# A gathered expert layer: the last unit's first V rows land in the U slots, and the last sums leave in four parts

## The edit

V gathers 240 to 243, the first four of the last unit, land in the four U slots. GpSimd issues them right after V gather 235, ahead of 236 to 239; each waits for the dot of one of the last four U gathers. The remaining 12 V gathers of that unit keep the ring of 8, where each moves up by four places: 244 to 247 follow group 232 to 235, 248 to 251 follow group 236 to 239, and 252 to 255 follow group 244 to 247. TensorE counts `summed` after each of the four banks of the very last group, VectorE adds each bank (512 columns) by itself, and each is stored by a DMA of its own.

```diff
+        V_IN_U = PK * (UNITS - 1)
+        def v_ring(n):
+            return n if n < V_IN_U else n - U_RING
+        def v_group_in(r):
+            return (r if r < V_IN_U else r + U_RING) // 4
+        def v_slot(n):
+            if V_IN_U <= n < V_IN_U + U_RING:
+                return u_slots[:, n - V_IN_U, :]
+            return v_slots[:, v_ring(n) % V_RING, :]
+        def v_landing(n):
+            if V_IN_U <= n < V_IN_U + U_RING:
+                return u_landed[n - V_IN_U], (PK * UNITS // U_RING + 1) * 16
+            return v_landed[v_ring(n) % V_RING], (v_ring(n) // V_RING + 1) * 16
...
-            for t in range(NT):
-                sp.wait_ge(merged, 2 * (t + 1))
-                sp.dma_start(out[0, t * P:(t + 1) * P, :], x1[:, t, :]).then_inc(stored, 16)
-            sp.wait_ge(stored, 16 * NT)
+            sp.wait_ge(merged, 2)
+            sp.dma_start(out[0, 0:P, :], x1[:, 0, :]).then_inc(stored, 16)
+            for c in range(4):
+                cols = slice(c * BANK, (c + 1) * BANK)
+                sp.wait_ge(merged, 2 + c + 1)
+                sp.dma_start(out[0, P:2 * P, cols], x1[:, 1, cols]).then_inc(stored, 16)
+            sp.wait_ge(stored, 16 * 5)
...
+                if V_IN_U <= n < V_IN_U + U_RING:
+                    pool.wait_ge(u_free, PK * UNITS - U_RING + n - V_IN_U + 1)
                     pool.sem_inc(pool_passed, 1)
-                pool.indirect_dma_start(v_slots[:, n % V_RING, :], None, peer_v[0],
+                elif n >= V_RING:
+                    pool.wait_ge(v_free, v_group_in(v_ring(n) - V_RING) + 1)
+                    pool.sem_inc(pool_passed, 1)
+                pool.indirect_dma_start(v_slot(n), None, peer_v[0],
...
-                gather_v(n // PK, n % PK)
+                if n == V_IN_U - 4:
+                    pool.wait_ge(v_ids, UNITS)
+                    for i in range(U_RING):
+                        gather_v(V_IN_U + i)
+                if not V_IN_U <= n < V_IN_U + U_RING:
+                    gather_v(n)
...
+            def merge_last():
+                for c in range(4):
+                    dve.wait_ge(summed, c + 1)
+                    cols = x1[:, 1, c * BANK:(c + 1) * BANK]
+                    dve.tensor_tensor(cols, cols, (small, pair_d)[c // 2][:, c % 2, :], ALU.add).then_inc(merged, 1)
...
-                        pe.wait_ge(v_landed[(n + g) % V_RING], ((n + g) // V_RING + 1) * 16)
+                        pe.wait_ge(*v_landing(n + g))
...
-                                            v_slots[:, (n + g) % V_RING, c * BANK:(c + 1) * BANK],
+                                            v_slot(n + g)[:, c * BANK:(c + 1) * BANK],
                                             start=h == 0 and q == 0, stop=h == PH - 1 and q == 3)
-                    ins.then_inc(v_free, 1)
+                        if n == PK * UNITS - 4:
+                            ins.then_inc(summed, 1)
+                    if n < PK * UNITS - 4:
+                        ins.then_inc(v_free, 1)
```

More of the change, by code:

```diff
@@ L378, in hybrid_block @@
         merged = sem("merged")
+        summed = sem("summed")
         stored = sem("stored")
@@ L636, in gather_u, with gather_v @@
                                         ).then_inc(u_landed[n % U_RING], 16)
[L638 to L642, removed]
+            def gather_v(n):
+                u, m = n // PK, n % PK
+                if V_IN_U <= n < V_IN_U + U_RING:
+                    pool.wait_ge(u_free, PK * UNITS - U_RING + n - V_IN_U + 1)
                     pool.sem_inc(pool_passed, 1)
-                pool.indirect_dma_start(v_slots[:, n % V_RING, :], None, peer_v[0],
+                elif n >= V_RING:
+                    pool.wait_ge(v_free, v_group_in(v_ring(n) - V_RING) + 1)
+                    pool.sem_inc(pool_passed, 1)
+                pool.indirect_dma_start(v_slot(n), None, peer_v[0],
                                         bass.IndirectOffsetOnAxis(ap=v_eid[:, u, m // 4, m % 4:m % 4 + 1], axis=0)
-                                        ).then_inc(v_landed[n % V_RING], 16)
+                                        ).then_inc(v_landing(n)[0], 16)
             pool.wait_ge(w_used, n_pq)
@@ L1452, in weights_of, with merge_first @@
                                   .broadcast_to([P, PK, GROUP]), ALU.mult).then_inc(weighed, 1)
[L1454 to L1458, removed]
+            def merge_first():
+                dve.wait_ge(v_free, 4 * PH)
+                for i, ps in enumerate((A, B)):
+                    cols = x1[:, 0, i * 2 * BANK:(i + 1) * 2 * BANK]
                     dve.tensor_tensor(cols, cols, ps[:, :, :].rearrange("p b n -> p (b n)"),
                                       ALU.add).then_inc(merged, 1)
+            def merge_last():
[3 more added lines that the diff above has]
+                    dve.tensor_tensor(cols, cols, (small, pair_d)[c // 2][:, c % 2, :], ALU.add).then_inc(merged, 1)
             def next_tick():
@@ L1530, in _ @@
                 if u == PH + 2:
-                    merge(0)
+                    merge_first()
             weights_of(UNITS - 1)
-            merge(1)
+            merge_last()
         @block.tensor
```

## What the kernel has to compute

```python
def block(args):
    hb, eb, gb = args
    u = peer_u[eb]
    act = jax.nn.gelu(jnp.einsum('bthkd,btd->bthk', u, hb), approximate=False)
    vv = peer_v[eb]
    return jnp.einsum('bthk,bthkd->btd', gb * act, vv)
...
x = x + peer_ffn(rms_norm(x, g_norm2), w_peer_q, peer_keys, peer_u, peer_v)
```

## Where the time went without the edit

| what | value |
|---|---|
| time, median of 3 runs | 2666.01 us (2665.3 to 2668.18) |
| profiled execution: its own time / its span | 2667.7 us / 2666.1 us |
| busy share of the span: TensorE, VectorE, ScalarE, GpSimd | 63%, 61%, 32%, 23% |
| moved by the DMA engines, slices 23 to 39 of the 40 (page, part 2) | 420 GB/s in each |
| the same, slice 40 | 295 GB/s |
| chain that ended last: its largest share | DMA of U rows 34% |

### Its profile

How to read it: one execution, slowest core, us unless ns; L and a number is a source line. 1 busy time by engine, 2 the same in 40 slices (tenths; PEclk the granted TensorE clock), 3 DMA queues, 4 the chain that set the end, 5 groups by cost and what they waited for, 6 DMA issues and landing times.

```text
span 2666.1 us, 29457 instructions
## 1 busy us (share of the span) xinstructions
PE 1690.1 (63%) x9753; PEld 1262.6 (47%) x9753; DVE 1621.8 (61%) x2476; ACT 866.5 (32%) x1738; POOL 620.9 (23%) x617
## 2 busy tenths in 40 slices
PE   7899999999999999999941232232232222223225
PEld 6798888888888988878940000000000000000001
DVE  5887637766766766675777666566544444444440
ACT  4466445545555554445432222201200000000000
POOL 1000000001001001040115444433443333333332
PEclk9799999999999999999976666666656666666567
DMA  5244555655565556566669999999999999999997
GB/s 179 80 150 142 169 172 187 198 189 176 178 197 182 171 181 202 167 215 195 246 233 370 420 420 420 420 420 420 420 420 420 420 420 420 420 420 420 420 420 295
DMA packets 210988, 774.26 MB, mean 290 GB/s; under 512 B 18920, under 2 KB 54112, under 8 KB 143456
## 3 DMA queue, kind: packets, MB, share of 16 engines
q0 software_dynamic: 75584, 549.49, 50.1%
q1 hardware_dynamic: 134832, 223.61, 26.4%
q10 hardware_dynamic: 496, 0.23, 0.0%
HBM read 771.09 MB, written 2.16 MB: 290 GB/s over the span
## 4 chain that ended last, share of the span: by engine, by line
PE 43%; DMA 37%; DVE 11%; issue 6%; POOL 2%; ACT 1%; DVEq 0%; POOLq 0%; ACTq 0%; SPq 0%
DMA u_slots<-in_peer_u_dram,eid 34%; PE accA L1561 5%; PE accA L1563 5%; PE accA L1562 5%; DVE u_slots L1429 4%; PE accB L1561 4%; PE accB L1563 4%; PE accB L1562 4%; PE accB L1553 2%; PE accB L1554 2%; PE accB L1555 2%; DMA v_slots<-in_peer_v_dram,v_eid 2%; PE small L1571 1%; DVE w_lo L1010 1%; PE pair_d L1553 1%
## 5 line engine op out<-in xcount | busy, mean ns | idle before, releaser
L1429 DVE CUSTOM_DVE_ANT_0 u_slots<-u_slots,h 128x2048 f32<-128x2048 f32 x256 | 586.5, 2292 | 534.6 <-DMA u_slots<-in_peer_u_dram,eid 534.6
L1010 DVE TENSOR_TENSOR w_lo<-w_raw,w_hi 128x1024 fp32r<-128x1024 f32 (+1 forms) x420 | 523.3, 1256 | 293.0 <-ACT w_hi L678 291.6
L678 ACT ACTIVATE w_hi<-w_raw 128x1024 fp32r<-128x1024 f32 (+1 forms) x420 | 442.1, 1057 | 423.3 <-PE accB L1563 139.8
L634 POOL DMA_INDIRECT u_slots<-in_peer_u_dram,eid x256 | 251.1, 981 | 821.8 <-DVE dots L1429 568.7
L1888 PE MATMUL accA<-v_slots,weight 128*32 128x512 f32 x512 | 114.2, 1041 | 505.5 <-DMA v_slots<-in_peer_v_dram,v_eid 505.5
L983 ACT ACTIVATE gelu_s<-dots 32x4 f32<-32x4 f32 x256 | 52.9, 207 | 1037.6 <-DVE dots L1429 1034.9
L1888 PE MATMUL small<-v_slots,weight 128*32 128x512 f32 x512 | 112.4, 1025 | 414.0 <-DMA v_slots<-in_peer_v_dram,v_eid 414.0
L644 POOL DMA_INDIRECT v_slots<-in_peer_v_dram,v_eid x256 | 268.7, 1050 | 122.2 <-issue 90.1
L1888 PEld LDWEIGHTS accA<-v_slots,weight 128*32 128x32 f32 x512 | 21.8, 158 | 574.0 <-issue 574.0
L1888 PEld LDWEIGHTS small<-v_slots,weight 128*32 128x32 f32 x512 | 21.4, 155 | 482.3 <-issue 482.3
L1553 PE MATMUL accB<-act_hi,w_hi 128*128 128x256 f32 x512 | 145.1, 283 | 1.8 <-ACT ya L844 1.1
(11 more groups left out here) (365 smaller groups left out, 3737.7 us busy)
## 6 DMA issues: line engine op xcount, KB each, us to landing
w_raw<-in_w_in_dram SPq DMA_DIRECT2D x168, 512.0 KB, 3.6
w_raw<-in_w_in_dram SPq DMA_DIRECT2D x128, 256.0 KB, 3.1
w_raw<-in_w_o_ssm_dram SPq DMA_DIRECT2D x64, 512.0 KB, 3.9
w_raw<-in_w_o_attn_dram SPq DMA_DIRECT2D x32, 512.0 KB, 4.2
w_raw<-in_w_out_dram SPq DMA_DIRECT2D x32, 512.0 KB, 4.3
w_raw<-in_w_peer_q_dram SPq DMA_DIRECT2D x32, 512.0 KB, 4.5
cum_row<-cum_dram POOLq DMA_DIRECT2D x8, 1024.0 KB, 7.5
w_raw<-in_w_uq_dram SPq DMA_DIRECT2D x8, 512.0 KB, 5.9
```

The costliest lines, as they stand in the source:

```text
L634: pool.indirect_dma_start(u_slots[:, n % U_RING, :], None, peer_u[0], bass.IndirectOffsetOnAxis(ap=eid[:, u, k:k + 1], axis=0)).then_inc(u ...
L678: act.activation(w_hi[:, slot, :, 0:w], w_raw[:, slot, :, 0:w], ACT.Copy).then_inc(hi_split, 1)
L1010: dve.tensor_tensor(w_lo[:, slot, :, 0:w], w_raw[:, slot, :, 0:w], w_hi[:, slot, :, 0:w].bitcast(F32), ALU.subtract).then_inc(lo_split, 1)
L1429: dve.tensor_tensor_reduce(slot, slot, h2[:, u // PH, :], 1.0, 0.0, ALU.mult, ALU.add, dots[:, u % 2, k:k + 1]).then_inc(u_free, 1)
```

## On the chip

New time over old: 0.998, so close to no change.

| | before | changed |
|---|---|---|
| time, median of 20 runs each | 2667.56 us (2664.22 to 2672.27) | 2661.74 us (2658.37 to 2665.20) |
| ratio to before, 95% interval | | 0.998 (0.9973 to 0.9987) |
| profiled execution: its own time / its span | 2667.7 / 2666.1 us | 2663.76 / 2661.2 us |

The kernel became faster by 5.8 us by the medians, by 5.3 by the ratio (3.5 to 7.2 by its interval). Two parts of the trace made it: fewer lost microseconds between the gathers (1.6), and a shorter end behind the last matmul (3.3). What is left of a single pair of traces is scatter, and it has to be taken out first.

What follows compares the result with a forecast made beforehand. The prediction took the kernel to be bound by the gathers where the change acts. Gathers 2, adds 1.7 and store 1.5 us summed to 5.2 us less, 0.2% of the time: 2660.8 us, range 2657 to 2665.

Steps and rivals of the forecast that it cites:

- the adds at the end: After the last matmul: one add of half the size, 0.65 us, replaces two of 1.22 us; 1.7 us less.
- the store at the end: After the last add: only a quarter of the 1 MB store, 0.6 us, stays behind; up to 1.9 less, 1.5 taken.
- the gathers: V gathers at the end stage, from 2600 us: four more slots win 2 us of the 3.3 to be had.
- what four more slots could win: V gathers 240 to 255: they took 43.3 us where the full rate needs 40, so 3.3 us to be had.
- groups 236 to 243 land together: Gathers 236 to 239, issued behind 243's wait for the last dot, land with 240 to 243 by 2619.5 us.
- the place of what is not won: Refill for 252 to 255: waits for groups 236, 240, 244; starts at about 2637 to 2640, queue just running dry.
- the dip: The 10 us after 2600 us: 224 GB/s, DMA share 0.59, because GpSimd has no free slot to gather into.
- The case that the prediction named against itself: End stage: groups at 6.6 us each, last rows 2 us later, small stores as long as the large: about 2666.5 us.
- the nearly equal chances: Whole kernel: faster by over 0.2% 0.47, within 0.2% 0.48, slower by over 0.2% 0.05.

## Review

### Why the prediction was right, and where its steps were off

It forecast 2660.8 us, 5.2 less than before, in three terms: the adds at the end, the store at the end, and the gathers. (A group of four V gathers is named below by its first, and the last dot is VectorE's last product with U rows, just ahead of the part that the change touches.) Measured were 2661.74 us, 5.8 less by the medians of 20 runs and 5.3 by the ratio (0.998, interval 0.9973 to 0.9987). The main cause is the shorter end: from the last matmul to the end of the span it took 3.4 us instead of 6.7. With only the end changed the kernel took 2663.31 us, ratio 0.9982 (0.9973 to 0.9991). The gathers gave 1.6 us in the traces; with them changed alone the ratio was 0.9992 (0.9983 to 1.0001), which by the times alone is not clear of no gain.

**Adds: 1.7 forecast, 1.7 measured.** Before, two adds of 1.2 us followed the last matmul. With four adds of 512 columns and the store left single, the time from the last matmul to the end of the span fell from 6.7 to 5.0 us. Three of the four adds lie under the matmuls of the following banks, and only one of 0.69 us stays.

**Store: 1.5 forecast, 1.6 measured.** With the store split too, the same time fell from 5.0 to 3.4 us, in the changed kernel and with the end changed alone. The first three quarters leave while TensorE and VectorE still work; behind the last add stands a quarter, and the part of a store that doesn't shrink with its size. The Trainium skill, "DMA: Bandwidth & Descriptors", section "Anatomy of one DMA — SWDGE (gpsimd) path", puts one DMA at about 2.0 us fixed, most of it the confirmation of the write, plus its bytes at 436 GB/s; by that an estimate for 1 MB is 4.4 us and for 256 KB 2.6. The traces agree within 0.5 us, though these stores are issued by SyncE: from issue to landing the 1 MB took 3.9 us and a quarter 2.3.

**Gathers: 2 forecast, 1.6 measured.** The prediction took 3.3 us as what four more slots could win. That was read rightly from the trace: four gathers take 10.0 us, and 3.3 us more than four times that were spent up to the last landing. From the last dot to the start of the last group of matmuls it took 53.55 us before, 52.05 with the gathers changed alone and 51.92 with the whole change. But one trace of a kernel is one draw: the same stage with the gathers of before took 54.0 us in the kernel with only the end changed, and 53.0 in the one with four adds and one store. So by these traces the gain of the gathers lies between 1.0 and 2.1 us, and what was to be had between 2.7 and 3.7. The step that groups 236 to 243 land together was right too: 20.2 us after group 232.

**One step inside that term was wrong: the place of what is not won.** The prediction put it at the last refill (252 to 255), behind three groups of matmuls at 5.4 to 6.6 us each. TensorE took 5.2 us for group 236 and about 3.6 for 240 and 244, since its granted clock had risen to 1.00 (2.4 GHz) by 2626 us while the first ran mostly at 0.50 (1.2 GHz); the last refill was issued from 2636.0 us on and its group landed on time, 9.96 us behind the one before. The 1.5 us went at group 248 instead. Its refill waits for group 236, and the prediction gave that wait no price, though it had group 236 land 10 us later. That the term still came within 0.4 us is in part luck. These rows show GpSimd's refill for 248 in the timeline of the changed kernel:

```profile
2627.48 0.94 POOL L672 DMA_INDIRECT v_slots<-in_peer_v_dram,v_eid  x1 [14.94 <-PE pair_d L1928]
...
2630.51 0.94 POOL L672 DMA_INDIRECT v_slots<-in_peer_v_dram,v_eid  x1 [2.10 <-PE pair_d L1928]
```

The first is issued 26.7 us after the last dot, and then comes a pause of 2.1 us before the second. With the gathers in the order of their numbers the same refill was issued 16.4 us after the last dot; the same pause was there and group 248 landed on time, 9.97 us after the group before. From the last dot to the last group it took 51.2 us in that kernel.

**One step stays open: whether the dip holds the whole loss.** The prediction took the dip of the kernel before (224 GB/s and a DMA share of 0.59 from 2600 to 2610 us) for the place of the loss. The stretches behind it speak for that, since the engines idle nowhere else up to 2650 us (the last two columns are the mean share of the DMA engines and GB/s):

```profile
2610.00:2620.00 10.00, 4.96 (x32) 1.39 (x24) 0.00 (x0) 0.00 (x0) 4.25 (x5) 0.71 0.99 387
2620.00:2630.00 10.00, 5.71 (x32) 1.39 (x32) 0.00 (x0) 0.00 (x0) 1.75 (x3) 0.77 1.01 419
2630.00:2640.00 10.00, 5.34 (x32) 1.58 (x32) 0.00 (x0) 0.00 (x0) 5.17 (x6) 0.74 1.00 380
2640.00:2650.00 10.00, 6.33 (x32) 1.57 (x32) 0.00 (x0) 0.00 (x0) 1.15 (x2) 0.58 0.99 414
```

At the landings the loss shows up later than the dip. Group 236 started 9.98 us after 232, across the dip; 0.7 us went at group 240 and 2.7 at 248. The other dips behave alike. In the changed kernel and with the gathers changed alone (shares of 0.82 and 0.84 from 2620 to 2630 us) the next group, 244, landed on time and 248 came 1.5 and 1.7 us late. With the gathers in the order of their numbers (0.62 from 2630 to 2640 us) 248 landed on time and 252 came 1.0 us late. In the two other kernels (0.64 from 2600 to 2610 us in both) 236 was on time and 240 late by 1.0 and 0.3 us. So in all six traces the group that was already under way landed on time, and the one behind it was late. That the 2.7 us at group 248 of the kernel before are the dip's too is not shown: with the same gathers and a like dip the losses at 240, 244, 248 and 252 were 1.0, 1.8, 1.0 and 0 us in the kernel with only the end changed, and 0.3, 0.8, 0.3 and 1.3 in the one with four adds and one store. The rows at a share near 1.00 that moved only 387 and 380 GB/s add something that a share of busy time doesn't show.

**What looked like a gain and isn't.** In the pair of traces the last group of matmuls is 1.5 us shorter (5.1 against 6.5). The difference is where in the group the clock rose. TensorE's granted clock in the last stretches of the changed kernel:

```profile
2652.00:2654.00 2.00, 1.29 (x8) 0.53 0.00 0
2654.00:2656.00 2.00, 2.00 (x16) 0.62 0.00 0
2656.00:2658.00 2.00, 1.73 (x19) 1.00 0.53 203
```

and of the kernel before:

```profile
2654.00:2656.00 2.00, 2.00 (x12) 0.50 0.00 0
2656.00:2658.00 2.00, 2.00 (x13) 0.50 0.00 0
2658.00:2660.00 2.00, 1.37 (x12) 0.84 0.00 0
```

The same 64 matmuls took 6.5 us with the gathers changed alone, 6.6 with the end changed alone, 6.1 with four adds and one store, and 5.4 with the gathers in the order of their numbers. The two kernels with equal gathers (6.5 and 5.1) and the two with equal ends (6.6 and 5.1) don't agree, so neither part of the change sets it by itself; that both together do isn't excluded by one trace of each. The Trainium skill, "TensorE: Matmul & The Clock Gate", section "Part 1: The HAM clock gate", says that the same kernel runs a different number of slow matmuls before the clock rises from one run to the next. No two traces here are of one kernel; that six kernels spread from 5.1 to 6.6 us fits it.

The case that the prediction named against itself, each group at 6.6 us and each small store as long as the large one (2666.5 us), didn't come: the groups took 5.2, 3.6 and 3.6 us, and a quarter store landed in 2.3 us. That the gain sits right at 0.2% was forecast by the nearly equal chances (0.47 and 0.48), and 20 runs don't tell on which side it lies.

### What to carry to other kernels

At the end of a kernel, count what follows the last matmul: adds and stores cut along the banks hide all but the last piece, and their worth can be read from the rows of before (here 3.2 us forecast, 3.3 measured). For a bandwidth-bound stage with a ring, measure landing to landing against the undisturbed step (here 10.0 us), and up to the last landing: across the dip (a mean share of 0.59 to 0.84 over 10 us) the next landing was on time in all six traces here, and the one behind it was late. When a new order makes a landing later, price the wait of every refill that hangs on it, not only of the last. Compare two traces from a mark that lies just ahead of the change, since the start of the stage alone scattered by 3.8 us here, more than either part of the change gave; and take more than one trace for a gain of 1 or 2 us, since the stage itself scattered by 1.0 us.

### What the runs showed of the hardware that was not expected

In all six kernels the start of the end stage (the last dot) scattered between 2598.2 and 2602.0 us, though nothing ahead of it differs but the slots and order of a few gathers. GpSimd paused between the first and the second gather of the refill for 248 to 251 in all six, for 1.9 us with the V slots of before and 2.1 us with the changed ones, where the others of that refill follow after 0.30; the cause is open. In the kernel with the gathers in order, a mean DMA share of 0.62 over 10 us (3.8 us of engine time) cost the next landing nothing and the last one 1.0 us.
